# Two transformer layers with a routed mixture of experts: expert weights loaded in longer runs, block rows turned with a stepped read

**Profile.** The page is one execution under the profiler, slowest core; times in us unless marked ns, Lnnn a source line. Parts: engine busy times, 40 slices in busy tenths (PEclk is TensorE's granted clock), DMA queues, the critical chain, the costliest instruction groups (busy, mean ns, idle before and its releaser), DMA issues.

```text
span 1502.0 us, 18376 instructions
## 1 busy us (share of the span) xinstructions
PE 1165.8 (78%) x6726; PEld 721.8 (48%) x6727; DVE 488.0 (32%) x996; ACT 348.0 (23%) x698; POOL 162.4 (11%) x188
## 2 busy tenths in 40 slices
PE   1698989789994699798988168899895678796780
PEld 0476854334443356465554058775443445453450
DVE  0652334665343122122121483025634111121112
ACT  1422122434211122122211231214431111121111
POOL 2100000000101110110011231500001101010001
PEclk9898999889996799999999568999996889898895
DMA  9615499971736499999998352155006699999962
GB/s 304 227 49 190 163 307 312 269 221 71 252 115 241 161 354 325 361 316 326 327 318 277 114 151 85 42 187 191 1 3 225 221 356 347 354 345 363 367 233 98
DMA packets 163909, 344.31 MB, mean 229 GB/s; under 512 B 27787, under 2 KB 56537, under 8 KB 157719
## 3 DMA queue, kind: packets, MB, share of 16 engines
q1 hardware_dynamic: 128118, 293.47, 56.5%
q0 software_dynamic: 35744, 50.22, 11.7%
HBM read 315.56 MB, written 27.97 MB: 229 GB/s over the span
## 4 chain that ended last, share of the span: by engine, by line
PE 54%; DMA 20%; DVE 13%; ACT 5%; SPq 4%; issue 4%; POOL 1%; DVEq 0%; POOLq 0%; ACTq 0%
DMA ring<-in_w_up_dram 14%; PE bank L900 14%; PE bank L760 8%; PE bank L850 6%; PE bank L914 5%; PE bank L758 5%; PE bank L802 3%; SPq L628 3%; PE bank L713 3%; PE bank L839 3%; ACT h_tok L1137 3%; PE bank L731 3%; DMA big<-hbuf 2%; DMA ring<-in_w_mod_dram 2%; PE bank L902 1%
## 5 line engine op out<-in xcount | busy, mean ns | idle before, releaser
L900 PE MATMUL bank<-ring,big 128*64 128x256 f32 x1344 | 330.9, 409 | 76.2 <-DMA ring<-in_w_up_dram 73.9
L902 PE MATMUL bank<-ring,big 128*64 128x256 f32 x1344 | 330.9, 409 | 0.0
L900 PEld LDWEIGHTS bank<-ring,big 128*64 128x64 f32 x1344 | 197.6, 149 | 197.7 <-issue 128.7
L902 PEld LDWEIGHTS bank<-ring,big 128*64 128x64 f32 x1344 | 197.6, 149 | 0.0
L760 PE MATMUL bank<-ring_parts,h_t_parts 128*128 128x384 f32 (+3 forms) x512 | 147.5, 368 | 16.6 <-DVE ring_parts L539 7.4
L1198 ACT ACTIVATE big<-bank 64x256 f32<-64x256 f32 x84 | 31.7, 377 | 482.5 <-PE bank L902 482.5
L760 PEld LDWEIGHTS bank<-ring_parts,h_t_parts 128*128 128x128 f32 x512 | 99.0, 202 | 29.4 <-issue 16.7
L731 PE MATMUL bank<-cst,h_tok 128*128 128x128 f32 x368 | 58.5, 311 | 66.8 <-DVE h_tok L1230 44.4
L1137 ACT ACTIVATE h_tok<-bank,stat 128x512 f32<-128x512 f32 (+1 forms) x120 | 72.6, 612 | 160.6 <-DVE stat L1476 135.1
L1681 DVE TENSOR_TENSOR big<-big,bank 64x256 f32<-64x256 f32 x84 | 35.5, 423 | 194.1 <-ACT big L1198 192.8
L802 PE MATMUL bank<-big 64*128 64x512 f32 (+3 forms) x240 | 87.2, 553 | 12.1 <-DVEq L1490 11.1
(11 more groups left out here) (202 smaller groups left out, 1537.4 us busy)
## 6 DMA issues: line engine op xcount, KB each, us to landing
ring<-in_w_gate_dram SPq DMA_DIRECT2D x32, 2048.0 KB, 19.6
ring<-in_w_up_dram SPq DMA_DIRECT2D x32, 2048.0 KB, 23.8
ring<-in_w_mod_dram SPq DMA_DIRECT2D x24, 2048.0 KB, 13.2
ring<-in_w_down_dram SPq DMA_DIRECT2D x16, 2048.0 KB, 22.9
h_t<-in_w_down_dram SPq DMA_DIRECT2D x8, 2048.0 KB, 21.7
h_tok<-in_w_down_dram SPq DMA_DIRECT2D x8, 2048.0 KB, 20.1
big<-hbuf POOLq DMA_DIRECT2D x50, 256.0 KB, 12.8
hbuf<-big POOLq DMA_DIRECT2D x42, 256.0 KB, 12.4
```

What stands on the lines that cost most here:

```text
L900: pe.matmul(gu[half][0:64, 0:256], hgt[:, k, :], wg[:, k, cols], start=(k == 0), stop=(k == KD - 1), tile_position=(0, 0))
L902: mm = pe.matmul(gu[half][64:128, 0:256], hgt[:, k, :], wu[:, k, cols], start=(k == 0), stop=(k == KD - 1), tile_position=(0, 64))
```

**Old kernel.**

- time, median of 3 runs: 1498.27 us (1495.66 to 1500.64)
- span of the profiled execution: 1502.0 us
- PE busy: 1165.8 us (78%)
- DVE / ACT / POOL busy: 488.0 / 348.0 / 162.4 us
- DMA: moved, mean rate: 344.31 MB, 229 GB/s
- expert weight loads, both layers: 96 x 2048 KB
- MoE of layer 0, about: 500 to 846 us of the span
- MoE of layer 1, about: 1160 to 1485 us of the span
- chain that ended last: PE 54%, DMA 20%, DVE 13%

**Task.**

```python
D_MODEL, EXPERT_HIDDEN, N_EXPERTS = 1024, 512, 16

def hier_moe(h, wr_g, br_g, wr_e, br_e, w_gate, w_up, w_down):
    ...
    combine = jnp.sum(jax.nn.one_hot(expert_id, N_EXPERTS, dtype=jnp.float32) * w_top[..., None], axis=1)
    y = jnp.zeros_like(h)
    for e in range(N_EXPERTS):
        hid = jax.nn.silu(h @ w_gate[e]) * (h @ w_up[e])   # w_gate, w_up: 1024 x 512
        y = y + (hid @ w_down[e]) * combine[:, e:e + 1].astype(h.dtype)   # w_down: 512 x 1024
    return y
```

**Change tried.** The order of a matrix's rows in SBUF changes. For gate and up, row `8*p + k` now lies on partition p, chunk k, so a partition's part is one run of 16 KB in DRAM. For down, row `256*a + 2*p + c` lies on partition p, chunk `2*a + c`, so a partition receives two runs of 8 KB. The contracted index must be in the same order on the other operand: the transposes of `hg` read every eighth column, those of `hid` every second column of a half. Sizes, slots, order of loads and the number of instructions of TensorE are the same.

```diff
             def load_weights(l, w, e, v):
                 j = ("w_gate", "w_up", "w_down").index(w)
-                s, k = expert_slots(l, v)[j], (8, 8, 4)[j]
-                if isinstance(e, int):
-                    src = io[w][l, e].rearrange("(k p) n -> p k n", p=P)
+                s = expert_slots(l, v)[j]
+                rows_of = io[w][l, e] if isinstance(e, int) else io[w][l, bass.ds(e, 1), :, :].rearrange("e r n -> (e r) n")
+                if w == "w_down":
+                    sp.dma_start(expert_weights(s, 4).rearrange("p (a c) n -> p a (c n)", a=2),
+                                 rows_of.rearrange("(a p c) n -> p a (c n)", a=2, c=2)).then_inc(slot_in[s], 16)
                 else:
-                    src = io[w][l, bass.ds(e, 1), :, :].rearrange("e (k p) n -> p (e k) n", p=P)
-                sp.dma_start(expert_weights(s, k), src).then_inc(slot_in[s], 16)
+                    sp.dma_start(expert_weights(s, 8).rearrange("p k n -> p (k n)"),
+                                 rows_of.rearrange("(p k) n -> p (k n)", k=8)).then_inc(slot_in[s], 16)
...
                     for k in range(KD):
-                        mm = pe.transpose(t_bank[:, k * BLOCK:(k + 1) * BLOCK], hg[0:BLOCK, k * P:(k + 1) * P],
+                        mm = pe.transpose(t_bank[:, k * BLOCK:(k + 1) * BLOCK], hg[0:BLOCK, k:D:8],
                                           ident[0:BLOCK, 0:BLOCK])
...
                     for k in range(2):
-                        c = 2 * half + k
-                        mm = pe.transpose(ht[half][:, k * BLOCK:(k + 1) * BLOCK], hid[0:BLOCK, c * P:(c + 1) * P],
-                                          ident[0:BLOCK, 0:BLOCK])
+                        mm = pe.transpose(ht[half][:, k * BLOCK:(k + 1) * BLOCK],
+                                          hid[0:BLOCK, 256 * half + k:256 * half + 256:2], ident[0:BLOCK, 0:BLOCK])
```

**After the run.** New time over old: 1.0534, so slower.

The changed kernel takes 1582.34 us (median of 4, 1574.56 to 1588.44) against 1499.45 us before: a ratio of 1.0534, 95% interval 1.0479 to 1.0588. It is slower by 5.3%, some 83 us, and lies outside the predicted range.

What follows compares the result with a forecast made beforehand. Layer 1 was taken as bound mostly by the weight stream, layer 0 mostly by TensorE. Sum: 1498 - 30 (layer 1 waits) - 12 (layer 0 waits) + 10 (transposes) + 8 (fetches and stores) = 1474 us, range 1440 to 1515 us.

Steps and rivals of the forecast that it cites:

- Faster loads: MoE weight loads: an expert's weights take 14.9 us instead of 18.2, saving 30 us in layer 1, 12 in layer 0.
- Small transfers among long packets: GpSimd's block fetches and stores share the DMA engines with the weight loads in both MoE stages; 8 us added.
- the way to the other side: Stores and fetches grow to some 20 us, GpSimd's loop paces both stages: 1525 us; slower by over 0.3%: 0.28.
- Stepped transposes: A block's eight transposes, reading every eighth column, double from 0.66 us; 0.23 us a block, 10 us over 42 blocks.

**Why the prediction was wrong.**

The main cause of the 83 us: weight packets of 8 to 16 KB slowed the stores and fetches of blocks that shared the DMA engines with them, up to 25.1 us instead of 14.9 us for a store, and GpSimd's loop, which waits for each store and fetch, became the pace of both MoE stages: the stores are 62% of the chain that ended last in layer 0's stage and 79% in layer 1's. With the weights in the same places but fetched in runs of 2 and 4 KB again, the kernel took 1505.34 us instead of 1582.34 us.

**Faster loads: the rate right, the waits saved more than forecast.** The prediction took 18.2 us down to 14.9 us for an expert's weights from the rate that longer runs showed elsewhere, and 42 us less waiting for weights. The rate came as forecast: 352 GB/s before and 417 GB/s changed per full share, in 4 us of each during a store (1.20 MB in 85.2%, 1.65 MB in 99.0%). TensorE's waits for weights fell from 73.9 us to 10.2 us, 64 us; how much of this is the faster loads and how much TensorE coming later isn't told apart. All of it was given back: TensorE's waits for VectorE at the turns of `hid` rose from 18.2 us to 119.4 us, since VectorE's copy of the next block, which stands ahead of `hid` in its program, waited for the late fetch (235.8 us instead of 9.8 us). Faster loads alone do pay where weights limit: with runs of 4 KB layer 1's stage took 308.6 us instead of 318.6 us, while layer 0's took 381.1 us instead of 357.4 us.

**Small transfers among long packets: this step failed.** The prediction put 8 us on it. The runs showed some 77 us in its place, the difference between 1582.34 us and the 1505.34 us with the runs of 2 and 4 KB put back, and that net of what the faster loads gave. The mechanism was seen and even named as the way to the other side, with a store of some 20 us and 1525 us, but it was given the smaller chance, and 1525 us is too low by 57 us as well. Two rows should have moved it into the sum. One was the store's 12.4 us beside TensorE's 12 us a block: the loop had no room in layer 0, and GpSimd already waited for its own store in 23 of 42 turns. Layer 1 had some: its 18 blocks took 318.6 us, 17.7 us each. It grew by 29 us and layer 0 by 54 us.

The other row was the 32.6 us of a transfer of 128 KB among 8 KB runs, which was cited and then not used. It was also misread: it isn't the price of 128 KB. It is the landing of the last of four transfers, 768 KB in all, that GpSimd issued within 2.8 us:

```profile
199.55 0.70 POOL L1729 DMA_DIRECT2D ring<-in_b_mod_dram  x1 [15.09 <-PE bank L760]
200.24 0.69 POOL L1733 DMA_DIRECT2D ring<-in_norm_ffn_dram  x1
200.90 0.68 POOL L1729 DMA_DIRECT2D ring<-in_b_mod_dram  x1
201.57 0.68 POOL L1731 DMA_DIRECT2D ring<-in_norm_attn_dram  x1
```

What the same stretch of the kernel before does show, 200 to 226 us, is the turn of one packet for one beside packets of 7.8 KB (packets, MB, share):

```profile
q1 hardware_dynamic: 919, 7.14, 90.0%
q0 software_dynamic: 898, 0.76, 12.0%
```

The price can be worked out from rows, as an estimate. A store brings 29 small packets to each engine (462 fewer packets under 512 bytes for each store taken off GpSimd's queue), and each waits for one weight packet: 598 weight packets in 4 us on 16 engines before are 0.107 us a turn, 121 in 4 us after are 0.53 us. 29 x 0.107 is 3.1 us, 29 x 0.53 is 15.3 us: 12.2 us more, where the store under load grew from the median of 12.4 us to the 24.2 and 24.4 us of the first two in layer 1. The slowest store rose in step with the mean packet, 14.9, 17.2, 21.2 and 25.1 us at 2.4, 4, 8 and 12 KB, and the times with it, 1500, 1511, 1550 and 1582 us.

**What pulled the other way, and why the result isn't worse.** When the loop holds TensorE up, the weight slots fill and the load queue goes empty; then a store lands in some 9 us (9.1 us at 704 us, where the load queue passed 8 packets in 13 us). That is why the median store is 13.7 us, only 1.3 us more, and why a median would have misled here.

**Stepped transposes: the right mechanism, a fair size.** The prediction had the eight transposes double from 0.66 us, lose 0.43 us in a wait behind them and cost 10 us in all. They take 1.05 us in the block read. With runs of 2 and 4 KB again and the stepped reads kept, TensorE's busy time for all the turns rose by 26 us (56.5 to 82.6 us), but the time rose by 5.5 us of medians, interval of the ratio 0.9993 to 1.0062: most went into the 18.2 us of waiting for VectorE at the hidden turns, which is nearly gone in that kernel. So the steps explain at most some 9 us of the 83 (0.62% of 1500).

**Row order in SBUF: no cause of its own.** The kernel at 1505.34 us has the same order.

**A theory that held only in part.** That fewer packets on GpSimd's queue would cure it was expected and didn't come: with the store on ScalarE's hardware queue the kernel took 1658.97 us and a store up to 37 us, where that queue passed one packet for 8.6 of the weights'. The store's landing was the largest line of the chain again, but ScalarE's own work now stood behind it too, so this run doesn't price the store alone. It leaves open how the engines share between these two queues. That GpSimd's waits could be loosened, so that the faster loads pay, wasn't tried.

**What to carry to other kernels.**

A longer run makes a bulk load faster and every transfer beside it slower; here, on GpSimd's queue, by about one long packet for each of its packets. Before lengthening packets, look for a loop that waits for small transfers, compare its turn with the pace of the work, and price the growth as packets of the small transfer on one engine times the time of one bulk packet. Read the slowest landing under load, not the median, and relieve that loop first. Look stage by stage: 4 KB runs helped the stage that weights limited and hurt the one whose loop had no room.

**What the runs showed of the hardware that was not expected.**

- GpSimd's 256 KB store is mostly small packets: 462 under 512 bytes. They and the weight packets went by turns, 119 to 121 in 4 us; ScalarE's queue got 32 against 276 in 8 us.
- A step of two is as dear as a step of eight for a transpose's weight load: with steps of two and eight both took 202 ns, against 137 and 138 ns contiguous. The Trainium skill, "SBUF — State Buffer", section "Door 1: The DMA port swizzle (why `[64,N]` ≈ `[32,N]`)", lets a float32 read step by up to four elements for free; the measurement decides, and here a step of two was not free:

```profile
L867 PEld LDWEIGHTS bank<-cst,big 64*128 64x128 f32 x352 | 45.4, 212 | 40.8 <-issue 40.3
L876 PEld LDWEIGHTS bank<-cst,big 64*128 64x128 f32 x168 | 17.2, 142 | 51.6 <-issue 48.9
```

These are the transposes of the kernel with 4 KB runs: the eight with a step of two, and the hidden ones, read contiguously.
